# First loads in another order, an early table load, and 40 products on zeros at the start of a two-layer streaming encoder

## What was changed

The two weight chunks and the eight input tiles share both load queues: SyncE issues chunk 0, tiles 1, 3, 5, 7, chunk 1 and then the constants; ScalarE issues the gains and tiles 0, 2, 4, 6. ScalarE then runs one small activation on a zeroed tile, which makes it load its function table there. TensorE runs 40 products of 64 x 64 on the zeroed tile (float32) into a PSUM bank that nothing reads at that time. Both wait for VectorE's memset of that tile.

```diff
+WARM = 40
...
         zero = place("zero", [P, 64])
+        first_use = place("first_use", [P, 1])
...
         x_sq = ev("x_sq", 0)
+        zeroed = ev("zeroed", 0)
...
-            for name in ORDER[0:RAW_SLOTS]:
-                load(0, name)
+            load(0, ORDER[0])
+            for t in range(1, KD, 2):
+                sp.dma_start(h[:, t, :], x_t[:, t, :]).then_inc(x_in[t].sem, 16)
+            load(0, ORDER[1])
             for dst, src in ((ones[:, :], ones_d), (cs[:, :], cos_sin), (ident[:, :], ident_d),
...
             act.dma_start(par[:, :], par_d[DEPTH]).then_inc(gain_in.sem, 16)
-            for t in range(KD):
+            for t in range(0, KD, 2):
                 act.dma_start(h[:, t, :], x_t[:, t, :]).then_inc(x_in[t].sem, 16)
+            act.wait_ge(zeroed.sem, 1)
+            act.activation(first_use[:, :], zero[:, 0:1], ACT.Copy)
...
-            dve.memset(zero[:, :], 0.0)
+            dve.memset(zero[:, :], 0.0).then_inc(zeroed.sem, 1)
...
             pe.sem_inc(made.sem, made.seed)
+            pe.wait_ge(zeroed.sem, 1)
+            for _ in range(WARM):
+                pe.matmul(ps[0:64, 7, 0:64], zero[:, :], zero[:, :], start=True, stop=True)
```

## The program it belongs to

```python
def layer_forward(x, p_i, pos, past, w, lb):
    h = x + 0.5 * swiglu(rmsnorm(x, w['ffn1_norm']), w['ffn1_up'], w['ffn1_down'])
    a = rmsnorm(h, w['mix_norm']) @ w['w_in']
    ...                                   # latent attention, window attention, gated recurrence
    h = h + jnp.concatenate([o_mla, o_swa, o_hg], axis=-1) @ w['w_out']
    h = h + 0.5 * swiglu(rmsnorm(h, w['ffn2_norm']), w['ffn2_up'], w['ffn2_down'])
    gate = jax.nn.sigmoid(rmsnorm(h, w['ple_norm']) @ w['ple_gate'])
    h = h + gate * (p_i @ w['ple_proj'])
```

## Baseline

| | before |
|---|---|
| time, median of 3 runs | 2405.84 us (2405.13 to 2409.23) |
| time of the profiled execution | 2412.24 us |
| span of the profiled execution | 2410.5 us |
| TensorE busy (share of the span) | 2358.1 us (98%) |
| VectorE busy | 1479.1 us (61%) |
| ScalarE busy | 850.8 us (35%) |
| GpSimd busy | 600.6 us (25%) |
| mean granted TensorE clock | 0.997 |

### One profiled run, no edit

How to read it: one execution, slowest core, us unless ns; L and a number is a source line. 1 busy time by engine, 2 the same in 40 slices (tenths; PEclk the granted TensorE clock), 3 DMA queues, 4 the chain that set the end, 5 groups by cost and what they waited for, 6 DMA issues and landing times. The chain is left out here.

```text
span 2410.5 us, 44172 instructions
## 1 busy us (share of the span) xinstructions
PE 2358.1 (98%) x18814; PEld 2287.3 (95%) x18814; DVE 1479.1 (61%) x1998; ACT 850.8 (35%) x1259; POOL 600.6 (25%) x450
## 2 busy tenths in 40 slices
PE   8999999999999999999999999999989999999997
PEld 8999999987799999999999999999967999999997
DVE  6574755787545574845656658457865457657466
ACT  4332323435533332323333323234366233223231
POOL 0331503101131422404305123040021415023043
PEclk9999999999999999999999999999999999999999
DMA  4222232211012222233221322332110222223221
GB/s 158 70 100 84 79 121 96 80 62 50 1 62 79 79 97 96 71 100 102 81 79 70 106 87 86 102 105 71 63 32 1 86 75 77 97 78 107 87 88 66
DMA packets 60306, 194.53 MB, mean 81 GB/s; under 512 B 9137, under 2 KB 13489, under 8 KB 60153
## 3 DMA queue, kind: packets, MB, share of 16 engines
q1 hardware_dynamic: 58864, 190.12, 23.7%
q10 hardware_dynamic: 1296, 2.38, 0.3%
HBM read 188.59 MB, written 3.88 MB: 80 GB/s over the span
## 5 line engine op out<-in xcount | busy, mean ns | idle before, releaser
L1730 PE MATMUL ps<-xg_hi,w_hi 128*128 128x288 f32 x3616 | 779.1, 297 | 12.7 <-DVE w_lo L1013 11.0
L1730 PE MATMUL ps<-xg_hi,w_lo 128*128 128x288 f32 x3616 | 774.3, 296 | 0.0
L1730 PE MATMUL ps<-xg_lo,w_hi 128*128 128x288 f32 x3616 | 774.1, 296 | 0.0
L1730 PEld LDWEIGHTS ps<-xg_hi,w_hi 128*128 128x128 f32 x3616 | 582.8, 189 | 16.7 <-DVE w_lo L1013 11.0
L1730 PEld LDWEIGHTS ps<-xg_lo,w_hi 128*128 128x128 f32 x3616 | 583.2, 189 | 0.0
L1730 PEld LDWEIGHTS ps<-xg_hi,w_lo 128*128 128x128 f32 x3616 | 582.9, 189 | 0.0
L1013 DVE TENSOR_TENSOR w_lo<-w_raw,w_hi 128x1024 fp32r<-128x1024 f32 x280 | 356.7, 1275 | 199.8 <-ACT w_hi L703 199.5
L703 ACT ACTIVATE w_hi<-w_raw 128x1024 fp32r<-128x1024 f32 x280 | 292.9, 1047 | 148.9 <-PE ps L1730 67.4
L1752 PE MATMUL ps<-ops_hi,w_hi 128*128 128x288 f32 x896 | 264.8, 296 | 0.0
L1752 PE MATMUL ps<-ops_lo,w_hi 128*128 128x288 f32 x896 | 264.4, 295 | 0.0
L1752 PE MATMUL ps<-ops_hi,w_lo 128*128 128x288 f32 x896 | 263.4, 294 | 0.0
(11 more groups left out here) (249 smaller groups left out, 2595.2 us busy)
## 6 DMA issues: line engine op xcount, KB each, us to landing
w_raw<-w_all SPq DMA_DIRECT2D x280, 512.0 KB, 3.3
raw_s<-w_all SPq DMA_DIRECT2D x64, 512.0 KB, 4.1
h<-x_t ACTq DMA_DIRECT2D x8, 288.0 KB, 7.6
y_t<-y SPq DMA_DIRECT2D x16, 144.0 KB, 1.9
uq_w<-uq SPq DMA_DIRECT2D x2, 768.0 KB, 5.2
p_raw<-p_t SPq DMA_DIRECT2D x2, 576.0 KB, 5.1
ukv_w<-ukv SPq DMA_DIRECT2D x2, 384.0 KB
ckv<-ckv_c SPq DMA_DIRECT2D x2, 256.0 KB, 5.2
```

The lines of the kernel that those rows point to most:

```text
L1730: ins = pe.matmul(ps[:, bank(u) + c, 0:HALF], w, m[:, k, c * HALF:(c + 1) * HALF], start=(k == kts[0] and i == 0), stop=(k == kts[-1] and ...
```

## Measured

Run time stayed within half a per cent, up by 0.35%.

The changed kernel takes 2414.91 us (median of 7, 2413.43 to 2415.12) against 2405.84 us for the kernel before (median of 7 beside it, 2403.24 to 2409.23). The ratio is 1.0035, with a 95% interval of 1.0022 to 1.0048: it became slower, by about 9 us.

What follows compares the result with a forecast made beforehand. TensorE would reach the first norm product at 26.3 - 1.3 - 2.4 = 22.6 us, but VectorE's sums, ready at 22.9, bound it. It moves from 26.31 to about 23.1, saving 3.2: 2402.6 us, range 2400.2 to 2405.6.

Steps and rivals of the forecast that it cites:

- can only move the moment: From about 27 us TensorE hardly waits, so only the first norm product's start moves and everything later shifts with it.
- the gain of the start: At the first norm product: it moves from 26.31 to about 23.1 us, 3.2 us saved.
- set down as noise: Whole kernel: three times before spread over 4 us, more than the gain; "within" by far the likeliest, same 0.79.
- the table load would leave the chain: Before the first product: only the table load leaves what precedes it, 1.3 us, so it starts near 9.7.
- the products on zeros take over the slow opening: TensorE's first 22 matmuls: zeros absorb their slow pace, 22 x 111 ns = 2.4 us more come off.
- The rival in which the 80 instructions for zeros last 19.3 us: TensorE's start: 40 products become 80 instructions at 241 ns, real work some 9 us late, about 2412.7 us; slower 0.04.
- should keep up: At the start: input tiles, on two queues and ahead of the second weight and the constants, arrive in time.
- the sums on VectorE at 22.9 us: Before the first norm product: VectorE's sums gain only the table load's 1.3 us, from 24.22 to 22.9.

## Looking back

### Why the prediction was wrong

The prediction was 2402.6 us, 3.2 us faster than before, with 2400.2 to 2405.6 as its range; the kernel takes 2414.91 us.

**The main cause: the new tile, not the work.** The change adds a tile of 32 bytes a partition for the early activation, in the middle of the list of tiles, and so moves all tiles behind it, the raw weight buffers among them. The kernel before with nothing but these 32 bytes added takes 2414.73 us, as much as the changed kernel's 2414.91, and 3.0 us more than the kernel before took on the same chip (2411.7 us). With the tile moved to the end of the list, the changed kernel is no slower than the kernel before on that chip (2411.07 us, ratio 0.9998, 0.9984 to 1.0011). On another chip, where the kernel before takes 2406.2 us, about what it took beside the changed kernel, 64 unused bytes and two other shifts of the tiles cost 7.6 to 8.8 us; the 32 bytes alone were not run there. What the addresses take away is a pace: in the dense FFN stages TensorE starts a product of 288 columns every 133.3 ns or, for a whole stage of 100 to 125 us, every 130.0 ns, at a granted clock of 1.00 in both. A stage of 100 us at the quicker pace is worth 2.5 us. With the old addresses two of four traces have such stages (one stage and three; the execution with three has a span of 2403.5 us, and the two without any 2411.9 and 2413.7 us). With moved addresses none of seven traces has one. Nothing else behind the start differs by more than a microsecond: from the reciprocal of the first norm to the end, the nine traces without the quick pace took 2384.5 to 2385.5 us, the one with one such stage 2382.2 us and the one with three 2376.5 us. The untraced executions agree: with moved addresses and the old start, the four kernels tried took 2412.1 us or more in all 37 executions; the kernel before took less than 2411 us in 66 of 82, though in only 10 of 23 on the chip where its median was 2411.7 us. That the addresses cost the time is shown. That they do it through this pace in the untraced executions too is inferred from the sizes: the median of the kernel before lies some 9 us below its traced execution without the pace (2406.57 against 2415.50 us), the worth of three to four stages.

**The step of the prediction that failed** is its first: that the change "can only move the moment" of the first norm product, and everything later shifts with it, because TensorE hardly waits from 27 us on. The shift itself held: behind the reciprocal all traces without the quick pace take the same time to within a microsecond, so what the start gains by then is kept. TensorE hardly waited, too (busy 2302 of the 2330 us from 60 to 2390 us, against 2303 before). Wrong was the "only": busy is not the same as equally quick. The sum had no term for the pace of the 2,300 us behind the change, and the change reached that pace through the memory layout. Of the 12.3 us between forecast and result, the lost pace makes up some 9; the other 3.2 are the gain of the start, which did not come. The spread of the kernel before (4 us in three executions, and a profiled execution 6.4 us above the median) was set down as noise; it fits a kernel that does not keep to one pace.

**The start: right in most parts, wrong in the one that set the end.** That the table load would leave the chain was right, and the first input tile came 0.57 us earlier as well: the first product ran at 9.12 us, where 9.7 had been predicted. That the products on zeros take over the slow opening was right: 134 ns for each product from the first on, against 241 ns for the first 22 before. The rival in which the 80 instructions for zeros last 19.3 us was far off; they took 6.42. That its 2412.7 us lies near the measured time is chance. Wrong was that the loads "should keep up", and with it the sums on VectorE at 22.9 us, which the first norm product waits for. ScalarE was through with the first two weight chunks at 13.58 us, over 2 us sooner than before, but the third one (chunk 2) still landed behind the constants, at 16.75 us, where it had landed at 15.46. ScalarE, which squares the tiles only after that chunk, waited 3.19 us for it, and the sums came at 24.98. Without the products on zeros, in the same order of loads, ScalarE had that chunk at 15.47; what held it up beside them was not found. With chunk 2 issued ahead of the constants, the sums came at 22.90, the norm product at 23.05 (predicted: 23.1), and that kernel takes 2411.41 us. That is 2.4 to 3.6 us below the 2413.77 to 2414.99 us of the four kernels with moved addresses and the old start, not all measured beside it, and agrees with the predicted gain of 3.2. That the sums meet the forecast so closely is partly luck: VectorE began its second split of a tile 1.83 us earlier, not 1.3, and lost half a microsecond of it again, most of it in a wait behind chunk 2.

**What was left of the start.** In the trace of the changed kernel the earlier start was worth 0.05 us at the reciprocal behind the norm product (28.20 against 28.25). TensorE had stood still for 3.0 us before that product, the granted clock was 0.50 in the 3.3 us that followed, and the product took 2.26 us, where it had taken 1.13. The same start in the kernel with the tile placed last had the gap too (2.76 us), but a granted clock of 1.00 and a norm product of 1.21 us behind it, and kept 1.3 us. Without the products on zeros, TensorE's slow opening filled the time until the sums were ready, and 1.9 us were kept.

**Apart from the address effect** the changed kernel is therefore about as good as the kernel before: it takes 2414.91 us, and the four kernels with moved addresses and the old start take 2413.8 to 2415.0 us. These were not all measured side by side, so a gain of a microsecond in either direction stays open.

**Open:** which tile's address matters, and by what mechanism. Moves of 32, 64 and mixed amounts all took the quick pace away; no run moved the raw buffers while everything behind them stood still. It is not the address of what these products read: in every run with a quick stage, its products read `xg` and `hid` tiles and the split weights `w_hi` and `w_lo`, which stand ahead of the new tile in the list and were moved by none of the changes. What moved is, in these stages, written and read by the loads, ScalarE, VectorE and GpSimd. Why some executions with the old addresses fall into the quick pace in some stages, and others in none, was not found.

### What to carry to other kernels

A change to the start of a kernel can move the addresses of every buffer behind a new tile; place new small tiles last, or test the new layout alone, before the time is put down to the work. When executions of an unchanged kernel spread by more than the gain that is looked for, compare the pace of its dense stages (products per stretch in the table of stretches) before the idle times. And when loads are reordered, follow each in-order engine to the next load that it waits for: the first tile came half a microsecond sooner here, and the wait for chunk 2 grew by three.

### What the runs showed of the hardware

- Back-to-back products of 288 columns, each with its own weight load of 128 x 128, have two steady paces at a granted clock of 1.00: 130.0 ns (starts 131 and 129 ns apart in turn) and 133.3 ns (one in four 140 ns behind the one before, the others 130 to 132 ns). The Trainium skill, "TensorE: Matmul & The Clock Gate", section "Wait — 56ns, not 53.3ns?", gives the columns at 2.4 GHz and about 2.5 ns more for each of back-to-back matmuls, which would be 122.5 ns here as an estimate with no term for the weight loads; both paces lie above it, and the measurement decides.
- Addresses of SBUF tiles changed the time of a whole kernel by 0.15% on one chip (32 bytes) and by 0.3% on another (64 bytes and two other shifts), without a change to any instruction's work. The Trainium skill, "SBUF — State Buffer", section "Operand start alignment", asks only for a multiple of the element size and says of its rule that it "is about legality, not speed"; the moves here are legal by it, and cost 3.0 us (32 bytes) and 7.6 us (64 bytes) all the same.
- A standstill of TensorE of 2.96 us was followed by a granted clock of 0.50 in one trace, and one of 2.76 us by a clock of 1.00 in another with the same start (norm product 2.26 and 1.21 us).
